# Two moves at the start of a decoder step: weight pieces issued a tile earlier, vector rows turned a product later

**Profile.** One profiled execution on the slowest core, in us unless ns is written; L12 is line 12 of the kernel. 1 busy time (PEld: TensorE's weight loads), 2 busy tenths in 40 slices (PEclk: granted clock), 3 DMA queues, 4 the chain that ended last, 5 costly groups with the idle time before them and its releaser, 6 DMA issues.

```text
span 1152.3 us, 16923 instructions
## 1 busy us (share of the span) xinstructions
PE 1010.7 (88%) x5509; PEld 619.7 (54%) x5509; DVE 630.6 (55%) x1134; ACT 350.8 (30%) x512; POOL 250.3 (22%) x394
## 2 busy tenths in 40 slices
PE   6999998973998798788999999989749999998787
PEld 6999996851333233234677776758513333333232
DVE  3323246555454454442649999795564564563427
ACT  3232215112343343330321222461123443442320
POOL 5444434002121121103410132000012212211130
PEclk9999999985999899899999999999859999999999
DMA  8552202069999999987714333500699999999955
GB/s 281 147 178 74 74 6 107 37 252 388 363 411 418 413 408 405 413 332 267 240 32 137 86 111 93 172 14 37 265 382 375 393 403 367 365 417 400 391 199 187
DMA packets 74782, 289.24 MB, mean 251 GB/s; under 512 B 15435, under 2 KB 33983, under 8 KB 48959
## 3 DMA queue, kind: packets, MB, share of 16 engines
q1 hardware_dynamic: 58312, 242.63, 54.5%
q0 software_dynamic: 12320, 26.51, 7.0%
q10 hardware_dynamic: 4103, 19.47, 4.6%
HBM read 279.01 MB, written 28.63 MB: 267 GB/s over the span
## 4 chain that ended last, share of the span: by engine, by line
PE 44%; DMA 27%; DVE 17%; SPq 4%; issue 3%; ACT 2%; POOL 1%; DVEq 0%; ACTq 0%; POOLq 0%
PE ps L1185 13%; DMA ring<-in_moe_w_down_dram 12%; DMA ring<-in_moe_w_up_dram 9%; PE ps L1384 9%; PE ps L1212 8%; DVE arena L1993 4%; DVE ring L1993 4%; PE ps L1399 4%; PE ps L1304 3%; SPq L519 2%; DMA arena<-x_rows_dram,now 2%; PE ps L1199 1%; PE ps L1370 1%; PE ps L1253 1%; POOL out_lo L1142 1%
## 5 line engine op out<-in xcount | busy, mean ns | idle before, releaser
L1384 PE MATMUL ps<-arena 128*64 128x512 f32 x1152 | 269.1, 622 | 33.4 <-DVE arena L1854 31.2
L1384 PEld LDWEIGHTS ps<-arena 128*64 128x64 f32 x1152 | 86.7, 143 | 210.8 <-issue 159.7
L1853 DVE COPY arena<-ring 128x1024 f32 x144 | 99.1, 688 | 105.3 <-SPq L601 42.6
L1399 PE MATMUL ps<-arena 128*64 128x512 f32 x576 | 131.5, 598 | 21.2 <-DVE arena L1870 21.2
L1199 PE MATMUL ps<-arena,ring 128*128 128x296 f32 x512 | 128.7, 413 | 2.3 <-SPq L537 1.5
L1185 PE MATMUL ps<-hT_hi,w_hi 128*128 128x296 f32 x384 | 114.5, 298 | 1.9 <-POOL w_lo L1001 1.3
L721 ACT COPY arena<-ring 128x1024 f32 x72 | 75.2, 1044 | 131.2 <-PE ps L1399 56.9
L1199 PEld LDWEIGHTS ps<-arena,ring 128*128 128x128 f32 x512 | 96.9, 190 | 32.7 <-issue 1.9
L1185 PE MATMUL ps<-hT_lo,w_hi 128*128 128x296 f32 x384 | 114.5, 298 | 0.0
L1185 PE MATMUL ps<-hT_hi,w_lo 128*128 128x296 f32 x384 | 114.2, 297 | 0.0
L1854 DVE COPY arena<-ring 128x1024 f32 x144 | 98.7, 685 | 0.0
(11 more groups left out here) (298 smaller groups left out, 1430.7 us busy)
## 6 DMA issues: line engine op xcount, KB each, us to landing
ring<-in_moe_w_gate_dram SPq DMA_DIRECT2D x64, 1024.0 KB, 8.1
ring<-in_moe_w_up_dram SPq DMA_DIRECT2D x64, 1024.0 KB, 10.6
ring<-in_moe_w_down_dram SPq DMA_DIRECT2D x64, 1024.0 KB, 11.0
ring<-in_sc_w_in_dram SPq DMA_DIRECT2D x12, 1024.0 KB, 11.9
ring<-y_rows_dram ACTq DMA_DIRECT2D x6, 1024.0 KB, 7.4
ring<-in_cf_w_pw_dram SPq DMA_DIRECT2D x4, 1536.0 KB, 15.5
ring<-in_sc_w_out_dram SPq DMA_DIRECT2D x2, 2048.0 KB, 7.9
x_rows_dram<-ring ACTq DMA_DIRECT2D x8, 512.0 KB, 2.9
```

Source lines behind the costliest of these rows:

```text
L1384: ins = nc.tensor.matmul(ps[own, B_GU, :], xT_e[:, k, own], w_gu[:, x, c, i * 2 * F:(i + 1) * 2 * F], start=(k == 0), stop=(k == C - 1))
L1399: ins = nc.tensor.matmul(ps[own, B_Y + half, :], hidT[:, k, own], w_dn[:, x, k, half * DH:(half + 1) * DH], start=(k == 0), stop=(k == FK ...
L1853: nc.vector.tensor_copy(as_gu(w_gu[:, 0, c, :]), gu_chunk(ranks[0], c))
```

**Starting point.**

| | before |
|---|---|
| median of 3 runs | 1159.43 us (1159.42 to 1160.08) |
| the profiled execution | 1154.05 us, span 1152.3 us |
| TensorE matmuls, busy | 1010.7 us, 88% of the span |
| VectorE / ScalarE / GpSimd busy | 630.6 / 350.8 / 250.3 us |
| 296-column matmuls of the first einsum (L1185) | about 298 ns each, starts 0.136 us apart, 13% of the chain of waits |
| granted TensorE clock, 7 to 240 us | 1.00 of full speed |

**Computes.**

```python
def short_conv_mixer(h, hist, w_in, conv_w, w_out):
    bcv = jnp.einsum("btd,de->bte", h, w_in)          # (592, 1024) x (1024, 3072)
    b_gate, c_gate, v = jnp.split(bcv, 3, axis=-1)
    full = jnp.concatenate([hist.astype(h.dtype), c_gate * v], axis=1)
    conv = causal_dwconv(full, conv_w)
    y = jnp.einsum("btc,cd->btd", b_gate * conv, w_out)
    return y, full[:, -(SC_WIDTH - 1):]
...
# per layer: mixer, LN(ALPHA * h + m), mixture of experts
# (4 groups, top 2 of 8 experts in one group), LN(ALPHA * h + f)
```

**Change tried.** SyncE waits for h tiles 0 to 3 instead of 0 to 4 before it issues the remaining pieces of slot 0 (and, behind them, those of the next slots). TensorE turns the vector rows ahead of product 2 instead of ahead of product 1. No other engine's program is changed.

```diff
@@ -465,8 +465,8 @@
             def load_mixer(n, pieces):
                 if n == 0:
                     sp.dma_start(*pieces[0]).then_inc(first_loaded, 16)
-                    for t in range(NT):
-                        sp.wait_ge(h_loaded[t], 16 if 0 < t < NT - 1 else 32)
+                    for t in range(NT - 1):
+                        sp.wait_ge(h_loaded[t], 32 if t == 0 else 16)
                 for dst, src in pieces[n == 0:]:
                     sp.dma_start(dst, src).then_inc(slot_loaded[place(n)], 16)
                     given[place(n)] += 16
@@ -1441,7 +1441,7 @@
 
             for p in PRODUCTS[0]:
                 j, r = p.index // 3, p.index % 3
-                if p.index == 1:
+                if p.index == 2:
                     turn_rows()
                 if p.index == 3:
                     pe.wait_ge(rows_act, 1)
```

**Predicted.** It took the tensor engine's own order of work to set the pace. A wait of 4.95 us less 1.55 us from earlier issue gave 3.4 us more, reaching the end in full: 1162.8 us, range 1161.0 to 1164.8 us.

**Outcome.** Change in run time: +0.43%.

| | before | after |
|---|---|---|
| median of 17 runs each | 1159.42 us (1154.0 to 1162.47) | 1162.29 us (1158.93 to 1167.91) |
| ratio | | 1.0043, 95% interval 1.0031 to 1.0056 |
| the profiled execution | 1154.05 us, span 1152.3 us | 1167.77 us, span 1166.0 us |
| first matmul of product 1 | 25.57 us | 24.73 us |
| first matmul of product 2 | 32.1 us (25.57 plus 48 matmuls of 0.136 us) | 35.80 us |

The ratio is 5.0 us of 1159.4, with 3.6 to 6.5 us as its interval; the medians are 2.9 us apart. The two profiled executions lie at opposite ends of their runs (1154.05 and 1167.77 us), so their spans say little of the change.

The account below looks back on a forecast made before the run.

Parts of the forecast that it names:

- The sum: Delay on TensorE: 4.95 us without products to multiply, less 1.55 us from the earlier issue, 3.4 us more.
- The earlier issue: Weight pieces issued from 13.28 instead of 14.85 us, about 1.55 us earlier; product 1 near 24.0 instead of 25.57 us.
- collision with the last h tile: If the early weight pieces collide with the last h tile, up to 1 us is added.
- The serial chain: Behind product 1: turn, ScalarE's copies, then rounding, remainder and start of product 2's matmuls, 4.95 us in all.
- From the begin of the turn to the first copy: First part of the wait behind product 1: 1.43 us, read from 23.07 to 24.50 us.
- The copies: ScalarE copies the turned rows and product 0's result before rounding product 2's weights: 1.40 us, to 25.90 us.
- The forecast delay of product 2: Product 2, which followed product 1 directly before, now comes after a wait; net 3.4 us more.
- TensorE has nothing to multiply: Behind product 1, TensorE multiplies nothing except the turn itself for 4.95 us.
- the delay reaches the end in full: Later weight loads wait for the same chain of products, so the 3.4 us were expected whole at the end.

**Why the prediction was right.**

The forecast was 1162.8 us, in a range of 1161.0 to 1164.8 us, slower; 1162.29 us were measured, ratio 1.0043. The direction and the mechanism hold. The size holds less well than the two times suggest: the forecast was 3.4 us more than before, the medians are 2.9 us apart, but the ratio puts the change at 5.0 us (3.6 to 6.5). The sum left out one cost, the fall of TensorE's clock, so part of the nearness is luck.

**The main cause is the hole on TensorE behind product 1.** The turn of the vector rows was moved on TensorE alone. ScalarE's order stayed: it waits for the turned rows, copies them, copies product 0's result, and only then rounds product 2's weights, of which GpSimd makes the remainder. TensorE waited 3.5 us for that remainder, and product 2 started at 35.80 us instead of 32.1. What shows that it is this and not something else in the change: with both moves kept and ScalarE's copies put behind its rounding for product 2, the hole was gone and the kernel took 1156.24 us, ratio to the kernel before 0.9982 (0.9961 to 1.0003), where the change has 1.0043 (1.0031 to 1.0056). The turn moved alone cost 9.0 us (1165.93 us, ratio 1.0078).

**The earlier issue was a gain, as forecast.** Issuing the weight pieces when four of the five h tiles have landed was put at 1.55 us. Alone it brought product 1 from 25.57 to 24.23 us, 1.34 us, and the time to 1156.59 us, ratio 0.9983 (0.9963 to 1.0004). No collision with the last h tile shows: that tile's turn began 1.41 us behind the fourth tile's in the changed kernel (13.81 to 15.22 us), and 1.52 us behind it before (13.28 to 14.80 us).

**The serial chain was sized at 4.95 us and measured 4.64** (31.16 us, where the turn's first weights are loaded, to 35.80 us, where product 2 starts). From the begin of the turn to the first copy it was put at 1.43 us, as in the kernel before, and took 1.22 us (31.16 to 32.38). Before, ScalarE was itself still rounding when the turn was done; the difference of two starts had another engine's delay in it. The copies took the 1.40 us that were forecast, but the rounding began 0.13 us before the last of them ended (33.66 against 33.79 us). The forecast delay of product 2 was 3.4 us. The measured one was 3.7, of which 0.53 us are the later h tiles of that execution, and 4.3 in a second one with 1.29 us of that kind: 3.2 and 3.0 us without them.

**Left out: the clock.** "TensorE has nothing to multiply" was priced at the length of the hole alone. Around its end the granted clock fell to 0.50, the lower of its two levels (1.2 of 2.4 GHz), from about 35 to 42 us in one execution and 37 to 40 us in another, and matmuls of 296 columns started 0.25 us apart instead of 0.136. From product 2's start to the last rounding of weights it cost 2.8 and 1.6 us (139.4 and 138.2 us where every kernel without the fall has 136.6). With the same wait filled by 14 matmuls whose result nobody reads, the clock stayed at 1.00, and the kernel took 1158.58 and 1158.68 us, against 1162.29 and 1161.06 us for the changed one. The Trainium skill, page "TensorE: Matmul & The Clock Gate", section "What's actually happening", calls the throttled clock the default state, which activity releases. The traces agree on the release, 1.00 again after some microseconds of matmuls; which level is the default no run here tests.

**That the delay reaches the end in full fits the changed kernel, and is not settled.** At the last rounding of weights, 169 us into the kernel before, the changed kernel was 6.5 and 5.9 us late in its two traces, or 6.0 and 4.6 us without the later h tiles; at the end it was 5.0 (3.6 to 6.5) and 3.9 us (1.9 to 6.1) late. The filled kernel was 3.0 and 3.2 us late at that rounding, but only 0.2 (2.3 less to 2.7 more) and 0.1 us (1.9 less to 2.2 more) at the end. No trace shows where it would be given back. The first matmul that turns the experts' rows (L1370) comes at 279.0 us before and at 281.6 us with the hole filled:

```profile
L1370 PE MATMUL ps<-ident,arena x288: 272/274/479, 279.0 to 1093.6; 128*128 128x128 f32 x144
```

```profile
L1370 PE MATMUL ps<-ident,arena x288: 272/273/480, 281.6 to 1101.9; 128*128 128x128 f32 x144
```

The second trace of the filled kernel has 281.9 us there, so 2.6 and 2.9 us are still left, and some 300 us further on (first matmul of L1199, 570.7 us before) the two are 6.2 and 4.6 us late. Each of these is one execution, and the times of one kernel spread over 8 us, so what becomes of the delay behind 280 us stays open.

**What to carry to other kernels.**

When a producer's work is moved on one engine, read the other engine's program from its wait for that work onward: all that stands behind the wait moves as well, and here the next weights stood there. Price a hole on TensorE by its length and, where the engine stands still in it, by the matmuls behind it at the lower clock, as rows of such holes show it. A duration taken as the difference of two starts on different engines holds only if the second engine was waiting; look at what it did in between, and take the same kind of row for a begin in both kernels.

**What the runs showed of the hardware that was not expected.**

- A hole of 3.5 us in an otherwise full TensorE was followed by the lower clock in all three traces that have it (the change twice, the turn moved alone), for about 3.5 us in one and 7 us in two. The same wait filled with matmuls was not, in two traces.
- A shorter idle stretch was followed by it too, in the one trace that has it: 2.52 us idle behind product 0, with the turn moved alone, and then a mean granted clock of 0.72 in 26 to 32 us. In the kernel before, a wait of 2.2 us there had the turn in it (1.32 us left idle), and the clock stayed at 1.00; so it did in the changed kernel with 0.93 us idle. That the few small matmuls of the turn had kept the clock up is likely by this, but not shown.
- The earlier pieces and the h tiles got along: 0.55 of the DMA engines' time was used in 14 to 16.5 us in the changed kernel and 0.10 before, with the last h tile on time.
